# A two-layer hybrid decoder on eight cores: in the last chunk, sums move from GpSimd to VectorE, the output product waits tile by tile, and the last two blocks are normalised singly

### Which function is being tuned?

```python
def hybrid_layer(x, ...):                     # twice; x: (B, L, 1024), 16 meta tokens in front
    h = rms_norm(x, g_pre)
    proj = h @ w_in                           # 1024 -> 8448
    (aq, ak, av, ag, rq, rk, rv, rg, cb, cc, cx, cg, merge) = split(proj)
    ya = sliding_window_attention(...) * silu(ag)
    yr = retention(...) * silu(rg)
    yc = cb * conv3(cc * cx) * silu(cg)       # three taps along the sequence, per channel
    branch_out = einsum('blgc,gcd->blgd', stack([ya, yr, yc]), w_branch)   # 3 x (512 -> 1024)
    gates = sigmoid(merge)                    # 3 x 1024
    mixed = sum(gates * branch_out, axis=branch) @ w_out
    return x + rms_norm(mixed, g_post)
```

### What does the change do?

For the last real chunk alone, `cv0`, `cvf`, `ms1` and `ms2` are issued on VectorE and no longer on GpSimd. The output matmul over tile k waits for the merged tile k alone, in every chunk; before, the first one waited for all eight tiles. In the last chunk blocks 2 and 3 are normalised each in a group of its own, and the nine steps of each stand right behind that block in the order; there is one more buffer of statistics.

```diff
+def norm_group(c, b, nreal):
+    alone = not c.meta and c.r == nreal - 1 and b == NB - 1
+    return b if b % 2 == 0 or alone else b - 1
...
-            if h == 1 and (b % 2 == 1 or b == c.nb - 1):
-                bs = [b - 1, b] if b % 2 else [b]
+            bs = [e for e in range(c.nb) if norm_group(c, e, len(reals)) == norm_group(c, b, len(reals))]
+            if h == 1 and b == bs[-1]:
...
-        zst = [sb([128, 24], F32, "zst%d" % k) for k in range(2)]
+        zst = [sb([128, 16], F32, "zst%d" % k) for k in range(3)]
...
+        def last_one(c):
+            return not c.meta and c.r == len(reals) - 1
+
+        def on_vector(c):
+            return c.i < 2 or last_one(c)
...
-                    pe.wait_ge(*at("ms2", c, 7))
                     pe.wait_ge(*w_here(c, "o", a))
                     pe.wait_ge(*gone(slot))
                     for k in range(8):
+                        pe.wait_ge(*at("ms2", c, k))
                         ins = e.matmul(ps[slot[0]][0:r, :], lhsT=x[:, k, b * 128:b * 128 + r], rhs=w[:, k, :],
...
# VectorE: cv0 and cvf
-                    if c.i >= 2:
+                    if not on_vector(c):
                         continue
...
# VectorE: ms1 and ms2, new there
+                elif kind == "ms1":
+                    if not last_one(c):
+                        continue
+                    A, B = (fb[f_of.of[("mixe", c.i, (a, g), 0)][0]] for g in G_ORDER[:2])
+                    v.wait_ge(*at("mixe", c, (a, G_ORDER[1])))
+                    e.tensor_tensor(out=A[:, 0:n], in0=A[:, 0:n], in1=B[:, 0:n], op=ALU.add).then_inc(done["ms1"], 1)
+                elif kind == "ms2":
+                    if not last_one(c):
+                        continue
+                    A, B = (fb[f_of.of[("mixe", c.i, (a, g), 0)][0]] for g in (G_ORDER[0], G_ORDER[2]))
+                    v.wait_ge(*at("ms1", c, a))
+                    v.wait_ge(*at("mixe", c, (a, G_ORDER[2])))
...
+                    e.tensor_tensor(out=(mxm if c.meta else mx)[:, a, 0:n], in0=A[:, 0:n], in1=B[:, 0:n], op=ALU.add
+                                    ).then_inc(done["ms2"], 1)
...
# GpSimd: cv0 and cvf
-                    if c.i < 2:
+                    if on_vector(c):
                         continue
...
# GpSimd: ms1 and ms2
+                    if last_one(c):
+                        continue
```

More of the change, by code:

```diff
@@ L775, in build_program, with group @@
         rst = [sb([128, 112], F32, "rst%d" % k) for k in range(2)]
-        zst = [sb([128, 24], F32, "zst%d" % k) for k in range(2)]
+        zst = [sb([128, 16], F32, "zst%d" % k) for k in range(3)]
+        def group(c, b):
+            return norm_group(c, b, len(reals))
         a_of = Slots(order, place, 5, {"sm": lambda c, a: [ends(c, "yae", a)]})
@@ L780, in build_program @@
         r_of = Slots(order, place, 2, {"bn": lambda c, a: [ends(c, "rfin", c.nb - 1)] if a == 0 else []})
-        z_of = Slots(order, place, 2, {
-            "zq": lambda c, a: [ends(c, "zf", (min(a[0] + 1, c.nb - 1), 1))] if a[1] == 0 and a[0] % 2 == 0 else []})
+        z_of = Slots(order, place, 3, {
+            "zq": lambda c, a: ([] if a[1] or group(c, a[0]) != a[0] else
+                                [ends(c, "zf", (max(b for b in range(c.nb) if group(c, b) == a[0]), 1))])})
         def landed(key):
@@ L1297, in scalar_program @@
                     slot = bank.of[("o", c.i, a, 0)]
-                    s = z_of.of[("zq", c.i, (b - b % 2, 0), 0)]
+                    s = z_of.of[("zq", c.i, (group(c, b), 0), 0)]
                     act.wait_ge(*at("o", c, a))
@@ L1301, in scalar_program @@
                     act.wait_ge(*gone(s))
-                    q = 2 * (b % 2) + h
+                    q = 2 * (b - group(c, b)) + h
                     e.activation(out=ps[slot[0]][0:r, :], in_=ps[slot[0]][0:r, :], func=AF.Square,
@@ L1660, in vector_program @@
                                            op0=ALU.add, op1=ALU.mult).then_inc(done["mixe"], 1)
+                elif kind == "ms1":
+                    n = c.W
+                    if not last_one(c):
[4 more added lines that the diff above has]
+                elif kind == "ms2":
+                    n = c.W
+                    if not last_one(c):
[3 more added lines that the diff above has]
+                    v.wait_ge(*at("mixe", c, (a, G_ORDER[2])))
+                    if not c.meta and c.r:
+                        v.wait_ge(*at("o", reals[c.r - 1], (NB - 1, 1)))
+                    elif not c.meta:
+                        v.wait_ge(*at("bT", None, 3))
+                    e.tensor_tensor(out=(mxm if c.meta else mx)[:, a, 0:n], in0=A[:, 0:n], in1=B[:, 0:n], op=ALU.add
+                                    ).then_inc(done["ms2"], 1)
                 elif kind == "zrs":
@@ L1663, in vector_program @@
                     b, k = a
-                    bs = [b] if b + 1 == c.nb else [b, b + 1]
+                    bs = [x for x in range(c.nb) if group(c, x) == b]
                     nbb = len(bs)
@@ L1680, in vector_program @@
                     z = fb[f_of.of[("ze", c.i, a, 0)][0]]
-                    st = zst[z_of.of[("zq", c.i, (b - b % 2, 0), 0)][0]]
-                    v.wait_ge(*at("zrs", c, (b - b % 2, RSQRT)))
+                    g = group(c, b)
+                    st = zst[z_of.of[("zq", c.i, (g, 0), 0)][0]]
+                    v.wait_ge(*at("zrs", c, (g, RSQRT)))
                     v.wait_ge(*at("ze", c, a))
                     v.wait_ge(*at("gqs", metas[c.l]))
-                    e.scalar_tensor_tensor(out=z[0:r, :], in0=z[0:r, :], scalar=st[0:r, 8 + b % 2:9 + b % 2],
+                    e.scalar_tensor_tensor(out=z[0:r, :], in0=z[0:r, :], scalar=st[0:r, 8 + b - g:9 + b - g],
                                            in1=gpost[0:r, h * 512:(h + 1) * 512], op0=ALU.mult, op1=ALU.mult
```

### Where does the old version spend its time?

How to read it: one execution, slowest core, us unless ns; L and a number is a source line. 1 busy time by engine, 2 the same in 40 slices (tenths; PEclk the granted TensorE clock), 3 DMA queues, 4 the chain that set the end, 5 groups by cost and what they waited for, 6 DMA issues and landing times.

```text
span 2737.5 us, 54560 instructions; the slowest of 8 cores (2723.8 to 2737.5 us)
## 1 busy us (share of the span) xinstructions
PE 2631.2 (96%) x15619; PEld 1285.6 (47%) x15924; DVE 1893.8 (69%) x5043; ACT 1081.9 (40%) x2236; POOL 912.9 (33%) x820
## 2 busy tenths in 40 slices
PE   5899999999999999999999999999999999999996
PEld 2455545444454554544444444444444444444443
DVE  4767858577486776858668585776858577685753
ACT  2444435344352534535343343333334333333322
POOL 1014332433324333242322324333242333324243
PEclk9999999999999999999999999999999999999999
DMA  9979767767678766766667676977758787786662
GB/s 200 218 195 244 228 181 194 225 186 212 194 204 227 206 196 203 200 191 188 201 178 215 191 221 214 235 230 201 220 170 222 216 223 223 211 203 204 171 206 107
DMA packets 288298, 558.13 MB, mean 204 GB/s; under 512 B 163904, under 2 KB 164936, under 8 KB 281480
## 3 DMA queue, kind: packets, MB, share of 16 engines
q1 hardware_dynamic: 270632, 509.48, 61.3%
q0 software_dynamic: 17376, 45.16, 10.8%
HBM read 507.10 MB, written 78.71 MB: 214 GB/s over the span
## 4 chain that ended last, share of the span: by engine, by line
PE 81%; DVE 8%; DMA 4%; issue 4%; POOL 2%; DVEq 0%; ACT 0%; SPq 0%; POOLq 0%; ACTq 0%
PE ps L947 53%; PE ps L1124 10%; PE ps L1137 8%; PE ps L974 4%; DMA x<-x 2%; PE ps L993 1%; PE ps L1025 1%; PE ps L1009 1%; DMA wr<-w_packed 1%; DVE f L1659 1%; DMA k<-k 1%; PE ps L961 1%; POOL f L1776 1%; DVE f L1481 1%; DVE f L1685 1%
## 5 line engine op out<-in xcount | busy, mean ns | idle before, releaser
L947 PE MATMUL ps<-hT,wr 128*128 128x512 bf16 x7574 | 1750.7, 380 | 27.1 <-DVE f L1659 8.5
L947 PEld LDWEIGHTS ps<-hT,wr 128*128 128x128 bf16 x7808 | 743.8, 98 | 870.6 <-issue 35.1
L1230 ACT ACTIVATE k<-ps 128x512 bf16<-128x512 f32 x384 | 228.6, 595 | 666.0 <-PE ps L947 659.8
L1811 POOL TENSOR_TENSOR x<-f,x 128x512 f32<-128x512 f32 (+1 forms) x130 | 181.0, 1405 | 572.0 <-DVE f L1685 543.6
L1659 DVE SCALAR_TENSOR_TENSOR f<-k,ps 128x512 f32<-128x512 bf16 x384 | 254.7, 683 | 150.1 <-PE ps L1124 147.5
L1791 POOL TENSOR_TENSOR f<-f 128x512 f32<-128x512 f32 (+1 forms) x136 | 165.0, 1213 | 504.2 <-DVE f L1659 503.9
L1511 DVE CUSTOM_DVE_ANT_0 f<-ps,bias,nsink 128x256 f32<-128x256 f32 (+2 forms) x520 | 214.4, 468 | 130.1 <-PE ps L993 128.0
L1242 ACT ACTIVATE p<-f,ast 128x256 bf16<-128x256 f32 (+2 forms) x520 | 216.4, 488 | 86.2 <-DVE ast L1511 86.2
L1137 PE MATMUL ps<-wr,mx 128*128 128x512 bf16 x999 | 225.9, 379 | 4.8 <-POOL mx L1801 3.4
L1801 POOL TENSOR_TENSOR mx<-f 128x512 bf16<-128x512 f32 x128 | 171.7, 1341 | 69.0 <-DVE f L1659 58.8
L1217 ACT ACTIVATE f<-ps 128x512 f32<-128x512 f32 (+1 forms) x204 | 115.0, 570 | 176.0 <-PE ps L947 175.4
(11 more groups left out here) (177 smaller groups left out, 2973.7 us busy)
## 6 DMA issues: line engine op xcount, KB each, us to landing
wr<-w_bf SPq DMA_DIRECT2D x285, 512.0 KB, 5.4
wr<-w_bf SPq DMA_DIRECT2D x120, 768.0 KB, 5.9
wr<-w_bf SPq DMA_DIRECT2D x45, 1024.0 KB, 6.3
wr<-w_bf SPq DMA_DIRECT2D x120, 384.0 KB, 5.2
x<-x SPq DMA_DIRECT2D x64, 512.0 KB, 6.7
x<-xs SPq DMA_DIRECT2D x64, 512.0 KB, 6.5
xs<-x SPq DMA_DIRECT2D x32, 512.0 KB, 7.1
out<-x SPq DMA_DIRECT2D x32, 512.0 KB, 4.4
```

What stands on the lines that cost most here:

```text
L947: ins = e.matmul(ps[slot[0]][:, 0:c.W], lhsT=w[:, k, col:col + 128], rhs=x[:, k, 0:c.W], start=(k == 0), stop=(k == 7))
L1230: e.activation(out=k[:, 0:c.W], in_=ps[slot[0]][:, 0:c.W], func=AF.Tanh, scale=0.5).then_inc(done["tme"], 1)
L1811: e.tensor_tensor(out=x[0:r, hs], in0=z[0:r, :], in1=x[0:r, hs], op=ALU.add).then_inc(done["za"], 1)
```

### How fast was the old version?

| | |
|---|---|
| Profiled execution's own time | 2739.47 us |
| Span of its slowest core (2723.8 to 2737.5 us on the eight) | 2737.5 us |
| TensorE busy | 2631.2 us (96%) |
| VectorE busy | 1893.8 us (69%) |
| ScalarE busy | 1081.9 us (40%) |
| GpSimd busy | 912.9 us (33%) |
| Chain that ended last | TensorE 81%, VectorE 8%, DMA 4%, GpSimd 2% |

### What happened to the run time?

About level: a run takes 0.37% less time than it did.

The changed kernel took 2733.33 us (median of 8 runs) against 2741.98 us for the kernel before in the same comparison. The ratio of the undisturbed runs is 0.9963, 95% interval 0.9950 to 0.9976: faster by about 10 us, with an interval of 7 to 14 us. A few runs of either kernel took up to 3178 us, with one die at a lower granted clock (the share of its full speed at which TensorE was allowed to run); the ratio leaves them out.

The account below looks back on a forecast made before the run. TensorE, 96% busy, was taken to bound the kernel. Terms of 6, 1.7 and 1 us in the last chunk summed to about 9 us off 2740 us, giving 2732 us, range 2722 to 2743.

Parts of the forecast that it names:

- Convolution: Last chunk's convolution on VectorE: last product ready about when TensorE arrives, saving 4.4 + 2.4 us, called 6 us.
- Output matmuls: Last chunk: seven of the first eight output matmuls run during TensorE's 3.42 us wait, gaining about 1.7 us.
- The end: Last chunk's end: single norms start the last scaling up to 7 us earlier, nine more steps eat most; 1 us left.

### Why the sum came out right although two of its three terms did not

**The main cause.** The kernel became faster by 0.37% (interval 0.24 to 0.50%) mainly because TensorE no longer waits for the convolution of the last chunk. With the convolution's first scaling and last product on VectorE and nothing else changed, the time from the end of the last chunk's projections to the end of the span fell from 95.66 to 88.71 us, 6.95 us of the 8.85 us that the whole change gains there. Without the move of the convolution, the rest of the change gained 2.13 us.

**Convolution: right, and a little more than forecast.** The prediction held that a tile, handed before the change from VectorE to GpSimd and back, would need 3.7 us on VectorE alone and not 4.9 us, that the last product would then be ready when TensorE arrives, and that this gives 4.4 us of wait and 2.4 us of slow matmuls behind it, which it put down as 6 us together. Measured: 3.4 us a tile, no wait, and 4.39 + 2.33 = 6.72 us, so the unrounded sum was the better one. One tile in the kernel before (L1446 makes its input, L1776 is the first scaling, L1481 the first tap):

```profile
2636.54 0.68 DVE L1446 TENSOR_TENSOR u<-ps,k 128x512 bf16<-128x512 f32 x1
...
2637.46 1.56 POOL L1776 TENSOR_SCALAR f<-u,wcv 128x512 f32<-128x512 bf16 x1 [1.65 <-DVE u L1446]
...
2639.20 1.49 DVE L1481 SCALAR_TENSOR_TENSOR f<-u,wcv,f 128x512 f32<-128x512 bf16 x1 [1.97 <-POOL f L1776]
...
2641.46 0.68 DVE L1446 TENSOR_TENSOR u<-ps,k 128x512 bf16<-128x512 f32 x1
```

The same tile in the changed kernel:

```profile
2636.56 0.68 DVE L1462 TENSOR_TENSOR u<-ps,k 128x512 bf16<-128x512 f32 x1
...
2637.42 0.48 DVE L1480 TENSOR_SCALAR f<-u,wcv 128x512 f32<-128x512 bf16 x1 [0.18 <-DVE u L1462]
...
2638.42 0.75 DVE L1497 SCALAR_TENSOR_TENSOR f<-u,wcv,f 128x512 f32<-128x512 bf16 x1
...
2639.94 0.68 DVE L1462 TENSOR_TENSOR u<-ps,k 128x512 bf16<-128x512 f32 x1
```

The handing over for the first scaling was what paced it: GpSimd took 1.56 us for it, with VectorE idle 1.97 us, and VectorE takes 0.48 us. With the first scaling on VectorE and only the last product put back on GpSimd, a tile still took 3.36 us and TensorE didn't wait either. The last product on VectorE with the scaling left on GpSimd was not run.

Most of the 2.33 us behind the wait are clock, that is, TensorE ran at a lower granted clock (the share of its full speed that it is allowed). In the slowest core of the kernel before, the views of the wait and of the twelve branch matmuls behind it (us, busy time of TensorE, of its weight loads, of VectorE, ScalarE and GpSimd, then the granted clock) read:

```profile
2643.80:2648.20 4.40, 0.02 (x1) 0.05 (x2) 2.24 (x2) 0.60 (x1) 2.41 (x3) 0.74 0.54 179
2648.20:2653.00 4.80, 4.80 (x12) 1.65 (x13) 1.37 (x2) 0.00 (x0) 0.17 (x1) 0.53 0.01 3
```

Twelve matmuls at a granted clock of 0.53, so mostly at the lower of TensorE's two levels (1.2 and 2.4 GHz), fill 4.8 us; the changed kernel has 1.00 there and does as many in about 2.6 us. The prediction gave 0.91 for this stretch, but that is the mean of the 40 us around it. In the 4.8 us behind the wait, the eight cores have 0.50 to 0.73 before the change and 1.00 after it. The Trainium skill's page "TensorE: Matmul & The Clock Gate" (section "What's actually happening") names two states, 1.2 GHz when the array has been idle and 2.4 GHz when it is busy; this trace agrees, with 0.53 behind the wait and 1.00 without one.

**Output matmuls: the mechanism was right, the term was mis-sized.** The prediction counted seven matmuls that fit into the wait for the last merged tile, at 0.22 us each, and put down 1.7 us; seven at 0.22 us make 1.5 us. The wait did shrink by 1.80 us, from 3.42 to 1.62 us: the seven matmuls, and 0.28 us because VectorE's sums finished the last tile that much earlier behind the last branch matmul. These rows of the slowest core before the change (the end of the branch matmuls and GpSimd's last two sums) bear on which edit did most of it:

```profile
2701.35 1.03 PE L1124 MATMUL ps<-srg,wr 128*128 128x512 bf16 x4
2701.40 1.26 POOL L1801 TENSOR_TENSOR mx<-f 128x512 bf16<-128x512 f32 x1 [0.20 <-POOL f L1791]
...
2704.09 1.26 POOL L1801 TENSOR_TENSOR mx<-f 128x512 bf16<-128x512 f32 x1 [0.20 <-POOL f L1791]
```

Before the change GpSimd had the seventh tile merged only 0.28 us behind the last branch matmul (2702.66 us against 2702.38 us), so by the rows the wait tile by tile is the larger part. The two edits were not run apart, so this is argued and not shown.

But the stretch from the last branch matmul to the last output matmul fell from 19.18 to 15.60 us in the mean, 3.58 us. The forecast was made on the slowest core, whose stretch was 17.38 us; on six of the eight cores it was 19.07 to 20.19 us before, because their clock fell there too: in the first 4 us behind the wait the granted clock is 0.50 to 0.58 on these six and 1.00 on the other two. This fall was not in the term, and it is about half of the 3.58 us. Core 7 of the kernel before:

```profile
2697.39 16.77 PE L1137 MATMUL ps<-wr,mx 128*128 128x512 bf16 x64 [3.42 <-POOL mx L1801]
```

```profile
2693.00:2696.70 3.70, 0.97 (x5) 0.24 (x3) 1.55 (x3) 0.00 (x0) 3.50 (x3) 0.94 0.00 0
2696.70:2701.00 4.30, 3.61 (x9) 1.31 (x10) 0.00 (x0) 0.00 (x0) 0.25 (x1) 0.50 0.00 0
```

Its 64 matmuls start behind the wait at a granted clock of 0.50 and take 16.77 us, where the two cores at 1.00 took 13.97 us. After the change the clock is 1.00 on all eight cores, and the stretch is 15.60 or 15.61 us.

**The end: wrong in sign.** The prediction kept 1 us of gain for normalising blocks 2 and 3 singly and not as a pair. The end, from the last matmul on, became longer: 19.24 us against 17.79 us. The step that failed was the balance: the prediction did name nine more small steps, and that such a step takes 1.2 us beside one of GpSimd's additions, but took the earlier start for worth more than they cost. With blocks 2 and 3 as a pair again, and all else changed, the end took 18.27 us, so single norms cost 0.97 us. The other 0.5 us came with the rest of the change: in that run the first pair's steps begin 5.01 us ahead of the last matmul's end and not 5.29 us (5.01 or 5.02 us in the changed kernel too), and one small step of the second pair begins 0.2 us late, on all eight cores. Why they do was not settled. The held steps show in the changed kernel: three of 1.2 us behind the last matmul, among steps of 0.16 us, each beside an addition of GpSimd, against two in the kernel with the pair. The Trainium skill's page "SBUF — State Buffer" (section "SBUF: two separate sides") says that VectorE, with two inputs from SBUF, and GpSimd, when it reads SBUF, take a shared pair of ports as an exclusive lock for a whole instruction; the trace agrees, with a two-input step of 1.25 us that starts 0.03 us behind an addition of 1.26 us.

**The sum.** The three terms make 8.7 us, called 9 us, and 8.85 us were gained in the last chunk. That they agree so closely is luck: a convolution term that was 0.7 us too small and an output term that was 1.9 us too small nearly cancel an end that was 2.4 us too good. Only the convolution, the largest term, came out near its forecast and for the reason given.

### What carries over to other kernels?

Where the last chunk stands alone, look for the wait of the busiest engine and for which handover paces it; an engine that is busy ahead of it can have room there (VectorE: 31.5 of 40 us from 2580 us on, 7.6 of 30 us from 2660 us on, in the kernel before). Price a wait of TensorE by the wait plus the slower matmuls behind it, and read both on every core, since the slowest core of one execution may be the mildest case. Splitting a group of rows to start earlier also multiplies the small steps, and where those are held up beside another engine's additions, as here, the steps can cost more than the start gives (0.97 us here).

### What did the hardware show unexpectedly?

The same wait of 3.42 us (3.33 us on one core) cost different cores different amounts: two of the eight went on at 17.38 us for the stretch to the last output matmul and six needed 19.07 to 20.19 us, although all run the same program. The granted clock behind it was 1.00 on the two and 0.50 to 0.58 on the six. Behind the longer wait of 4.4 us all eight were slowed, by between 1.3 and 2.9 us. What sets the two mild cores apart was not settled. And a VectorE step on 128x1 or 128x2 elements takes 0.16 us alone, but 1.2 us, nearly as long as GpSimd's whole addition (1.26 us), beside one.
